# Moved exponentials, inverses, head sums, late sums and loads in a bidirectional encoder block

## The edit

On ScalarE the exponential of half 0 stands ahead of v's copy, and the inverse behind q's square. On VectorE k's head sums stand ahead of the mask of half 1. The inverses of the last two tiles, and GpSimd's products with them, move from ahead of gate 8 into the convolution's norm (behind gate 21 on ScalarE), and gate 24 instead of gate 8 waits for them; the last inverse has a buffer of its own. The last two sums of each block of the second norm come later on TensorE. The squares and roots of blocks 2 and 3 of the first norm come earlier, the loads of `w_u` wait for the load two places before, and the loads of `wx` 1 and 2 no longer stand behind the last products.

```diff
@@ layout
-    rd = fv(B_RD, 512).rearrange("p (a t) -> p a t", a=4)
+    rds = [fv(b, 512).rearrange("p (a t) -> p a t", a=4) for b in (B_RD, B_SQ)]
...
-    SS_AT = (2, 2, 2)
+    SS_AT = (2, 1, 1)
@@ tensor: merge, project_out, first FFN product
+                if tb >= 2 and c == 2:
+                    n2_sum(tb - 2, 6)
+                    n2_sum(tb - 2, 7)
...
+                if tb == 3 and c == 2:
+                    n2_sum(2, 6)
+                    n2_sum(2, 7)
...
-            n2_sum(tb, 6)
-            n2_sum(tb, 7)
...
                     mm.then_inc(sem("ffn_g"), 1)
+                    if nf == 0:
+                        n2_sum(3, 6)
+                        n2_sum(3, 7)
@@ scalar: start
         for b in range(NT):
+            if b in (1, 2):
+                squares(b + 1)
+                root(b + 1)
@@ scalar: inverse
-            if t >= 1:
+            if 1 <= t < 15:
                 e.wait_ge(sem("at_fin"), 2 * t)
+            if t == 15:
+                e.wait_ge(sem("red_q"), NE)
+                e.wait_ge(sem("red_k"), NK)
+            rd = rds[1 if t == 15 else 0]
@@ scalar: loop over the tiles
                 rms(n, KI[n], "ln_k", "red_k", "sc_k", ss_k, rs_k)
-            if 0 <= n - 4 < NE and ENT[n - 4][0] == 2:
-                inverse(n - 4)
+            if am:
+                expo(m, 0)
             if 0 <= n - 1 < NE and HASK[n - 1]:
...
                 e.activation(out=dst, in_=src, func=AF.Copy).then_inc(sem("v_cp"), 1)
-            if am:
-                expo(m, 0)
             if 0 <= n + 1 < NE:
...
                 e.activation(out=sq_q, in_=psb[0], func=AF.Square).then_inc(sem("sq_q"), 1)
+            if 0 <= n - 4 < NE and ENT[n - 4][0] == 2:
+                inverse(n - 4)
@@ scalar: gates
-            if k == 8:
+            if k == 24:
                 e.wait_ge(sem("at_fin"), 32)
...
-        inverse(NE - 2)
-        inverse(NE - 1)
...
                     e.activation(out=rstd, in_=rstd, func=AF.Exp, scale=-0.5).then_inc(sem("ln_rs"), 1)
+
+                    inverse(NE - 2)
+                    inverse(NE - 1)
                 if k in (27, 32, 38, 41):
@@ vector: loop over the tiles
                 scaled(n, 0, rs_q, qn, "ln_qr", "t_q", "sc_q")
+            if 0 <= n < NE and HASK[n]:
+                head_sums(KI[n], sq_k, ss_k, "sq_k", "ln_k", "red_k")
             if 0 <= m < NE and ENT[m][0] == 2:
                 mask(e, m, 1).then_inc(sem("mask_d"), 1)
...
             if 0 <= n < NE and HASK[n]:
-                head_sums(KI[n], sq_k, ss_k, "sq_k", "ln_k", "red_k")
                 scaled(KI[n], 1, rs_k, kn, "ln_kr", "t_k", "sc_k")
@@ gpsimd: loads of w_u at the start
-            if cc == 1:
-                e.wait_ge(sem("uw0"), 16)
-            if cc == 2:
-                e.wait_ge(sem("x1"), 16)
+            if cc >= 2:
+                e.wait_ge(sem("uw%d" % (cc - 2)), 16)
@@ gpsimd: the two products of a tile's end, now a function
+        def finish(t):
+            cols = slice(128 * t, 128 * t + 128)
+            rd = rds[1 if t == 15 else 0]
+            e.wait_ge(sem("fin_rd"), t + 1)
...
+            e.tensor_tensor(out=attn4[0:64, :, cols], in0=fb[t % 3][0:64, :, 0, :], in1=rd[0:64], op=ALU.mult).then_inc(sem("at_fin"), 1)
+            e.wait_ge(sem("at_fin"), 2 * t + 1)
+            e.tensor_tensor(out=attn4[64:128, :, cols], in0=fb[t % 3][64:128, :, 1, :], in1=rd[64:128], op=ALU.mult).then_inc(sem("at_fin"), 1)
+            e.wait_ge(sem("at_fin"), 2 * t + 2)
@@ gpsimd: loop over the tiles
-        for n in range(0, NE + 4):
+        for n in range(0, NE + 2):
...
-            if n == NE + 3:
-                e.wait_ge(sem("acc_a"), NE)
-                e.wait_ge(sem("acc_b"), NE)
-                e.dma_start(out=wx[1], in_=w_x[1]).then_inc(sem("wx1"), 16)
-                e.dma_start(out=wx[2], in_=w_x[2]).then_inc(sem("wx2"), 16)
...
+            if 0 <= n - 4 < NE - 2 and ENT[n - 4][0] == 2:
                 e.wait_ge(sem("rope_q"), min(n + 1, NE))
+                finish(ENT[n - 4][1])
...
+        e.wait_ge(sem("acc_a"), NE)
+        e.wait_ge(sem("acc_b"), NE)
+        e.dma_start(out=wx[1], in_=w_x[1]).then_inc(sem("wx1"), 16)
+        e.dma_start(out=wx[2], in_=w_x[2]).then_inc(sem("wx2"), 16)
@@ gpsimd: convolution's norm
         e.tensor_tensor(out=yc, in0=yc, in1=over_g(rstd), op=ALU.mult).then_inc(sem("lp"), 1)
+        e.wait_ge(sem("lp"), 2)
+        finish(14)
+        finish(15)
         load_g(9)
```

More of the change, by code:

```diff
@@ L1108, in load_g @@
             e.dma_start(out=gw_of[i], in_=w_g[i].rearrange("p (k m) -> p k m", k=8)).then_inc(sem(gw_sem[i][0]), 16)
+        def finish(t):
+            cols = slice(128 * t, 128 * t + 128)
+            rd = rds[1 if t == 15 else 0]
+            e.wait_ge(sem("fin_rd"), t + 1)
+            if t == 0:
+                e.wait_ge(sem("k_mm"), 32)
+                e.wait_ge(sem("v_mm"), 32)
+            e.tensor_tensor(out=attn4[0:64, :, cols], in0=fb[t % 3][0:64, :, 0, :], in1=rd[0:64], op=ALU.mult).then_inc(sem("at_fin"), 1)
+            e.wait_ge(sem("at_fin"), 2 * t + 1)
+            e.tensor_tensor(out=attn4[64:128, :, cols], in0=fb[t % 3][64:128, :, 1, :], in1=rd[64:128], op=ALU.mult).then_inc(sem("at_fin"), 1)
+            e.wait_ge(sem("at_fin"), 2 * t + 2)
         e.wait_ge(sem("tab"), 8)
-        for n in range(0, NE + 4):
+        for n in range(0, NE + 2):
             if n == 7:
```

## The computation

```python
h = rmsnorm(x, norm1_w)                       # x: 8 x 2048 x 1024
q, k, v, conv_in, gate_logits = split(h @ w_in)
q = partial_rope(rmsnorm(q, q_norm_w), cos, sin)   # 3 groups of 8 heads of 64
k = partial_rope(rmsnorm(k, k_norm_w), cos, sin)
for g, (window, dilation) in enumerate(((128, 1), (512, 4), (2048, 16))):
    o_g, lse_g = dilated_window_attention(q[g], k[g], v[g], dilation, window // (2 * dilation))
attn = sum(softmax(lses) * outs)              # equals sum of numerators / sum of denominators
y_a = attn @ w_o_attn
u = silu(layernorm(depthwise_conv(a * sigmoid(b))))   # 31 taps, 512 channels
y_b = u @ w_pw_conv
x = x + (g_a * y_a + g_b * y_b) @ w_out       # g = sigmoid(gate_logits + b_gate)
h2 = rmsnorm(x, norm2_w)
gt, up = split(h2 @ w_ffn_in)
x = x + (silu(gt) * up) @ w_ffn_out           # D_FF 2816
```

## Where the time went without the edit

| | before |
|---|---|
| time, median of 3 (lowest to highest) | 1270.95 us (1269.51 to 1339.11) |
| profiled execution | 1272.41 us |
| span of its slowest core (core 3) | 1270.9 us |
| TensorE busy | 1160.6 us, 91% |
| VectorE busy | 626.7 us, 49% |
| ScalarE busy | 430.0 us, 34% |
| GpSimd busy | 368.4 us, 29% |

### Its profile

One profiled execution on the slowest core, in us unless ns is written; L12 is line 12 of the kernel. 1 busy time (PEld: TensorE's weight loads), 2 busy tenths in 40 slices (PEclk: granted clock), 3 DMA queues, 4 the chain that ended last, 5 costly groups with the idle time before them and its releaser, 6 DMA issues.

```text
span 1270.9 us, 19893 instructions; the slowest of 8 cores (1249.7 to 1270.9 us)
## 1 busy us (share of the span) xinstructions
PE 1160.6 (91%) x6352; PEld 556.4 (44%) x6352; DVE 626.7 (49%) x882; ACT 430.0 (34%) x760; POOL 368.4 (29%) x503
## 2 busy tenths in 40 slices
PE   3998999999997776779699998899999999999998
PEld 0344554555563344345243443344444444444443
DVE  5456777777875556447914575521133211342135
ACT  4545666555544445544341222211100111001110
POOL 1006766666644345347204333010000000000000
PEclk9999999999997889989799999899999999999999
DMA  7933302200200000121275227533210233000015
GB/s 173 234 56 51 65 11 48 55 2 2 43 1 1 1 2 1 34 45 17 44 124 114 67 68 148 117 64 62 51 25 1 50 52 65 17 1 1 1 67 199
DMA packets 39539, 69.16 MB, mean 54 GB/s; under 512 B 19984, under 2 KB 20624, under 8 KB 37136
## 3 DMA queue, kind: packets, MB, share of 16 engines
q0 software_dynamic: 11808, 38.34, 17.5%
q1 hardware_dynamic: 27632, 29.56, 8.3%
HBM read 93.64 MB, written 8.39 MB: 80 GB/s over the span
## 4 chain that ended last, share of the span: by engine, by line
PE 74%; DVE 6%; ACT 5%; DMA 5%; issue 4%; SPq 4%; POOL 1%; ACTq 0%; DVEq 0%; POOLq 0%
PE ps_all L307 15%; PE ps_all L554 12%; PE ps_all L557 12%; PE ps_all L573 12%; SPq L252 4%; PE ps_all L342 3%; DMA arena<-xb 3%; PE ps_all L525 3%; PE ps_all L354 3%; PE ps_all L500 2%; PE ps_all L295 2%; PE ps_all L494 2%; PE ps_all L298 2%; DMA arena<-w_u 2%; ACT arena L638 1%
## 5 line engine op out<-in xcount | busy, mean ns | idle before, releaser
L307 PE MATMUL ps_all<-arena 128*128 128x512 bf16 x1112 | 277.7, 396 | 2.6 <-DVE arena L872 2.6
L1029 DVE TENSOR_TENSOR arena<-ps_all,arena 128x512 bf16<-128x512 f32 x88 | 60.9, 692 | 239.3 <-PE ps_all L557 239.2
L752 ACT ACTIVATE arena<-ps_all 128x512 f32<-128x512 f32 x88 | 52.5, 597 | 358.8 <-PE ps_all L554 358.7
L307 PEld LDWEIGHTS ps_all<-arena 128*128 128x128 bf16 x1112 | 123.6, 121 | 109.6 <-issue 27.6
L554 PE MATMUL ps_all<-arena 128*128 128x512 bf16 x704 | 168.0, 382 | 0.0
L557 PE MATMUL ps_all<-arena 128*128 128x512 bf16 x704 | 167.3, 381 | 0.0
L573 PE MATMUL ps_all<-arena 128*128 128x512 bf16 x704 | 152.4, 379 | 0.0
L354 PE MATMUL ps_all<-arena 128*128 128x512 bf16 x480 | 112.0, 397 | 17.5 <-ACT arena L710 17.5
L1051 DVE TENSOR_TENSOR arena<-ps_all,arena 128x512 f32<-128x512 f32 x96 | 66.4, 692 | 85.7 <-PE ps_all L573 85.7
L557 PEld LDWEIGHTS ps_all<-arena 128*128 128x128 bf16 x704 | 69.2, 98 | 84.1 <-issue 1.9
L554 PEld LDWEIGHTS ps_all<-arena 128*128 128x128 bf16 x704 | 69.2, 98 | 84.0 <-issue 1.9
(11 more groups left out here) (144 smaller groups left out, 1401.0 us busy)
## 6 DMA issues: line engine op xcount, KB each, us to landing
arena<-w_fi POOLq DMA_DIRECT2D x22, 512.0 KB, 5.2
arena<-w_a POOLq DMA_DIRECT2D x9, 1024.0 KB, 11.3
arena<-xb SPq DMA_DIRECT2D x32, 256.0 KB, 2.9
outT<-arena SPq DMA_DIRECT2D x32, 256.0 KB, 2.0
arena<-xb SPq DMA_DIRECT2D x3, 2048.0 KB, 11.9
arena<-w_fo POOLq DMA_DIRECT2D x22, 256.0 KB, 6.1
arena<-arena SPq DMA_DIRECT2D x128, 32.0 KB
arena<-w_g POOLq DMA_DIRECT2D x15, 256.0 KB, 4.0
```

The lines of the kernel that those rows point to most:

```text
L307: mm = e.matmul(psb[bank], lhsT=hT[:, kc, toks], rhs=w[:, kc, :], start=(kc == 0), stop=(kc == 7))
L1029: e.tensor_tensor(out=aT[tb][:, fi, :], in0=psb[2 * (nf % 2) + 1], in1=sgf[nf % 2], op=ALU.mult).then_inc(sem("ffn_a"), 1)
```

## Expected

The third attention group decides: no engine is full, and the order of work makes TensorE wait. Savings of 34 us (mask), 4 (clock), 7 (gate 8) and 7 (late sums) make 52: 1271 - 52 = 1219 us, range 1200 to 1243.

## Measured

New time over old: 0.9687, so faster.

The changed kernel took 1231.48 us (median of 4 runs, 1226.04 to 1249.86), the kernel before beside it 1270.23 us. The ratio is 0.9687, 95% interval 0.9643 to 0.9732: 38.75 us less.

What follows compares the result with a forecast made beforehand.

Steps and rivals of the forecast that it cites:

- the exponential, moved ahead, lets the mask's wait go: Third attention group: exponential follows the scores, TensorE's mask wait goes; 34 us saved of 41.5, tile 8 to 8.5 us.
- the inverse moved behind q's square has slack of several us: Third attention group: the inverse's 2 us delay next q root and GpSimd's ropes; slack absorbs most, small part given back.
- the prediction's own counter-case: Attention tiles: inverse and GpSimd's products become the new chain, period stays 10 us, kernel 1275 us; no separate chance given.
- the clock gives some 4 us more: Third attention group: if the granted clock is held, some 4 us more saved beyond the mask wait.
- the last inverses cost 7 us less at gate 8: Gate 8: last two inverses, now behind gate 21, no longer hold it up; TensorE waited 7.2 us, 7 us saved.
- the late sums give 7 us: Second norm: late sums moved two chunks later remove most of six TensorE waits totalling 9.6 us; 7 us saved.
- the loads at the start give nothing: Kernel start: the earlier loads were counted as nothing.

## Afterwards

### Why the prediction was right, and where its terms were off

The forecast was 1219 us, 52 us less; measured were 1231.5 us, 38.75 us less, within the range and faster by over 2%. The bulk came from where it was foreseen, the third attention group, but by two parts of the change and not by one.

**Main cause.** In the third attention group no engine was full. Each tile was paced by one chain across ScalarE, VectorE and TensorE: k's square, k's head sums (late, behind mask and adding up), k's root, the inverse of an older tile (2 us, which nobody awaited), v's copy, the exponential, the mask, the weighing. TensorE stood 41.5 us on the mask. The change cut this chain at two places, and either brings most of the gain by itself. With the head sums alone moved the kernel took 1241.7 us for 1270, the attention 31.3 us less, and the wait on the mask fell to 21.9 us. With ScalarE's order alone it took 1247.0 us, the attention 28.3 us less; the wait on the mask fell to 4.7 us, but 15.9 us on the ropes came. Both, with the rest of the change, gave 1231.5 us and 33.8 us. The gains don't add, since both remove the same wait.

**Step: the exponential, moved ahead, lets the mask's wait go, about 38 us in the attention with the clock.** Right in mechanism and nearly in size (33.8 us; the wait fell from 41.5 to 1.2 us, a tile from 10.9 to 8.1 us in the stretch from 360 to 460 us). The prediction gave k's head sums a side part only, and that was off: moved alone they carry as much as ScalarE's order. In that order it is being ahead of the inverse that counts, and not being ahead of v's copy: with the exponential ahead of the copy but behind the inverse the kernel took 1270.4 us, ratio 0.9975. Whether the inverse moved alone would do as much was not run.

**Step: the inverse moved behind q's square has slack of several us, a small part given back.** This failed: the slack was not there. TensorE waits 14.1 us for ropes that stand behind GpSimd's products, which wait for the later inverse. With the products put behind k's rope that wait fell to 4.2 us, the attention got 13.7 us shorter and the kernel took 1216.3 us. This was the prediction's own counter-case, that the inverse and the products become the new chain. It came true for about every second tile: 14.1 us of waits stand where 41.5 us had been.

**Step: the clock gives some 4 us more.** About right. From 360 to 460 us the granted clock on core 3 rose from 0.83 to 0.98. On core 6, which held 1.00 there before and 0.98 after, the attention got 30.5 us shorter (421.7 to 391.2), against 33.8 us on the mean of six cores. So the clock's share is 3.3 us and that of the waits 30.5 (34 foreseen), an estimate from these numbers. On core 6 the waits account for it: 45.3 us on the mask went down to 1.2, and 14.1 us on the ropes came, 30.0 us less. The Trainium skill, "TensorE: Matmul & The Clock Gate", section "What's actually happening", says that the throttled state is the default and activity lifts it. The rows agree in part: with the head sums moved and the waits on the mask at 21.9 us, all six cores had 1.00 from 360 to 460 us, but core 6 of the kernel before had 1.00 with 45.3 us of them. So what the clock gives differs from core to core, and the waits alone don't tell it.

**Step: the last inverses cost 7 us less at gate 8.** The term was mis-sized by most of it. Gate 8's wait went (6.0 us less up to the convolution), but gate 24 waited instead, 11.8 us. GpSimd's four products took 12.4 us there instead of 5.1, beside VectorE's large f32 operations. The 11.8 us cost only 2.8 us more up to the merge, as two waits of 10.2 us in total, in which TensorE had stood there for the convolution's norm, went into them; the prediction did not count these. With the inverses and products back ahead of gate 8, and the rest of the change kept, the kernel took 1233.7 us for 1231.5, and the intervals overlap. By the stretches the move is worth 3.9 us at an equal clock, and 1.1 us with the 2.8 us that merge and output product took longer in the changed kernel, where the granted clock was 0.97 to 0.99 on four of six cores. Whether that lower clock comes with the move stays open.

**Step: the late sums give 7 us.** About right. With the sums alone put back, merge and output product took 6.9 us longer and the feed-forward part 1.2 us less, as the last sums now stand there. The kernel took 1237.6 us, 6 us more, though by the whole times alone the intervals overlap. From before to after the stretch of merge and output product got only 4.2 us shorter, since other parts of the change cost 2 to 3 us in it; which ones isn't shown.

**Step: the loads at the start give nothing.** Right within the spread: the start got 1.3 us longer, and single cores took 88 to 96 us before and 90 to 96 us after. On core 3 a 5.4 us wait on weights went, and the squares of x came 5.0 us later.

Of the 13.3 us missing from the forecast, 4.2 are in the attention (38 foreseen, 33.8 measured), 3.8 with the late inverses (7 foreseen; 6.0 won and 2.8 lost up to the merge), 2.8 in merge and output product (7 foreseen, 4.2 measured), and 2.5 in the start and the feed-forward part, which were counted as unchanged.

### What to carry to other kernels

In a pipeline whose engines run fixed lists, look for work that nobody awaits (here the inverse) and for idle time of an engine just before a piece that others await (here VectorE's 2.66 us before the mask, with the head sums that ScalarE awaited standing behind it). Two repairs of one chain don't add: run each alone before adding up their terms. When work is moved out of a chain, follow what waits for it in turn, and look at what runs beside its new place and at the waits that stand there already.

### What the runs showed of the hardware

GpSimd's 64x512 products took 1.27 us in the attention and 3.06 to 3.13 us where VectorE ran its f32 additions and multiplications of 128x2048. VectorE paid too. Its multiplications of this one shape on core 3 of the changed kernel, beside GpSimd's work and then without it:

```profile
545.95 4.79 DVE L971 TENSOR_TENSOR arena<-arena 128x2048 f32<-128x2048 f32 x1 [1.74 <-ACT arena L741]
...
550.85 6.41 DVE L972 TENSOR_TENSOR arena<-arena,vecs_sb 128x2048 f32<-128x2048 f32 x1
...
563.90 3.16 DVE L971 TENSOR_TENSOR arena<-arena 128x2048 f32<-128x2048 f32 x1
...
586.27 2.29 DVE L972 TENSOR_TENSOR arena<-arena,vecs_sb 128x2048 f32<-128x2048 f32 x1
```

They took 4.79 and 6.41 us beside GpSimd's f32 operations of 128x2048 (the second for its first 4.3 us), 3.16 us beside its 64x512 products, and 2.29 us with GpSimd idle. The Trainium skill, "GPSIMD Engine Reference", section "Specifications", says that the two share their interfaces to SBUF and contend when VectorE has two SBUF inputs; these rows agree. The four moved products took 12.4 us in place of 5.1, and by estimate 7 us of the time that gate 24 waited are this.
